# Weight tables made under the prompt attention, dense states on row halves, decay bias under the outputs: a hybrid decoder layer on one core

**Profiler page.** How to read it: one execution, slowest core, us unless ns; L and a number is a source line. 1 busy time by engine, 2 the same in 40 slices (tenths; PEclk the granted TensorE clock), 3 DMA queues, 4 the chain that set the end, 5 groups by cost and what they waited for, 6 DMA issues and landing times.

```text
span 3584.5 us, 41057 instructions
## 1 busy us (share of the span) xinstructions
PE 3131.6 (87%) x16617; PEld 2355.2 (66%) x16617; DVE 1427.8 (40%) x2271; ACT 826.1 (23%) x1181; POOL 363.5 (10%) x314
## 2 busy tenths in 40 slices
PE   5899999782537799888959999999999999999986
PEld 2566666441436455547847888888888888888865
DVE  2522112155551333334463433333444333334458
ACT  1311111130112432331143222221222222212220
POOL 1100000104400201102011000000000000000020
PEclk8999999765657898989979999999999999999998
DMA  8766667404015598874332222222222222232252
GB/s 307 212 201 197 196 197 231 115 1 46 21 26 168 199 333 313 300 294 137 95 118 65 82 83 83 83 76 92 83 83 83 83 83 83 75 91 83 82 165 70
DMA packets 239905, 477.95 MB, mean 133 GB/s; under 512 B 47619, under 2 KB 58099, under 8 KB 237979
## 3 DMA queue, kind: packets, MB, share of 16 engines
q1 hardware_dynamic: 230532, 439.83, 39.1%
q0 software_dynamic: 9184, 35.49, 3.3%
HBM read 453.87 MB, written 21.37 MB: 133 GB/s over the span
## 4 chain that ended last, share of the span: by engine, by line
PE 79%; DVE 9%; DMA 4%; ACT 3%; issue 2%; POOL 2%; SPq 1%; DVEq 0%; ACTq 0%; POOLq 0%
PE ps L294 9%; PE ps L296 9%; PE ps L295 9%; PE ps L299 8%; PE ps L301 8%; PE ps L300 8%; PE ps L303 4%; PE ps L304 4%; PE ps L1542 2%; PE ps L1476 2%; PE ps L1494 2%; PE ps L572 2%; PE ps L1527 1%; DMA adr<-in_w_ada 1%; PE ps L1011 1%
## 5 line engine op out<-in xcount | busy, mean ns | idle before, releaser
L266 DVE TENSOR_TENSOR wlo<-raw,whi 128x1024 fp32r<-128x1024 f32 x344 | 431.6, 1257 | 969.9 <-ACT whi L261 969.9
L261 ACT ACTIVATE whi<-raw 128x1024 fp32r<-128x1024 f32 x344 | 362.9, 1056 | 1247.2 <-PE ps L304 1189.2
L294 PE MATMUL ps<-xhi,whi 128*128 128x512 f32 x1408 | 554.6, 394 | 13.7 <-DVE kT L2412 4.5
L296 PE MATMUL ps<-xhi,wlo 128*128 128x512 f32 x1408 | 549.1, 390 | 0.0
L295 PE MATMUL ps<-xlo,whi 128*128 128x512 f32 x1408 | 549.0, 390 | 0.0
L299 PE MATMUL ps<-whi,rhi 128*128 128x512 f32 x960 | 376.5, 392 | 15.7 <-DVE rsm L2214 14.1
L301 PE MATMUL ps<-wlo,rhi 128*128 128x512 f32 x960 | 374.4, 390 | 0.0
L300 PE MATMUL ps<-whi,rlo 128*128 128x512 f32 x960 | 374.3, 390 | 0.0
L294 PEld LDWEIGHTS ps<-xhi,whi 128*128 128x128 f32 x1408 | 265.0, 188 | 93.5 <-issue 37.4
L296 PEld LDWEIGHTS ps<-xhi,wlo 128*128 128x128 f32 x1408 | 265.0, 188 | 56.1
L295 PEld LDWEIGHTS ps<-xlo,whi 128*128 128x128 f32 x1408 | 265.1, 188 | 53.6
(11 more groups left out here) (497 smaller groups left out, 3842.2 us busy)
## 6 DMA issues: line engine op xcount, KB each, us to landing
adr<-in_w_ada SPq DMA_DIRECT2D x159, 512.0 KB, 5.9
pg<-in_cache_k SPq DMA_DIRECT2D x128, 512.0 KB, 6.1
pg<-in_cache_v SPq DMA_DIRECT2D x128, 512.0 KB, 5.0
raw<-in_w_up SPq DMA_DIRECT2D x128, 512.0 KB, 3.7
raw<-in_w_down SPq DMA_DIRECT2D x128, 512.0 KB, 3.7
raw<-in_w_in SPq DMA_DIRECT2D x64, 512.0 KB, 5.7
raw<-in_w_ada SPq DMA_DIRECT2D x33, 512.0 KB, 7.0
raw<-in_w_o SPq DMA_DIRECT2D x32, 512.0 KB, 5.4
```

Of the source, the lines that this page charges most:

```text
L261: nc.scalar.activation(whi[gl % NW][:, :, :], raw[gl % NR][:, :, :], ACT.Copy).then_inc(S("w_hi"), 1)
L266: nc.vector.tensor_tensor(wlo[gl % NW][:, :, :], raw[gl % NR][:, :, :], whi[gl % NW][:, :, :].bitcast(F32), ALU.subtract).then_inc(S("w_lo ...
L294: nc.tensor.matmul(acc[:, :], hw[:, k2, n], hi[:, k, :], start=st, stop=False)
L296: mm = nc.tensor.matmul(acc[:, :], lw[:, k2, n], hi[:, k, :], start=False, stop=en)
```

**Starting point.**

| | before |
|---|---|
| median of 3 runs | 3576.78 us (3575.56 to 3580.83) |
| the profiled execution | 3586.2 us |
| its span | 3584.5 us |
| PE / PEld / DVE / ACT / POOL busy | 3131.6 / 2355.2 / 1427.8 / 826.1 / 363.5 us |
| mean granted TensorE clock | 0.912 of 2.4 GHz |

**Computes.**

```python
h   = LN0(x) * (1 + scale1) + shift1
q, k, v, f_logit, u = split(h @ w_in)             # 8 heads of 128; u is 1024 wide
att = forgetting attention(q, k, v, logf)         # prompt: causal; sample: 2048 cached rows by page + 8 new
ssm = S5(u)                                       # 64 groups, 16 channels, 64 complex states each
mix = concat(att, ssm) @ w_o
x   = LN1(alpha * x + (1 + gate1) * mix)
x   = LN2(alpha * x + (1 + gate2) * (relu(LN0'(x) @ w_up)^2 @ w_down))
```

**Change tried.**

- The real and the imaginary table Y and bb are all made by POOL, inside the prompt attention. For that b, c are loaded right after the parameters of that stage, c is transposed by TensorE after the turn of head 0 and copied out by ACT, and the parameter steps come earlier on DVE: exponent and angle ahead of head 0's maxima, gain after head 0, powers after head 1.
- Xn, both parts, is made by DVE alone, six instructions a step. ACT evacuates Sj and the kernel response.
- The order on TensorE is now input steps, then kernel matmuls. D u is added by a small matmul with `dd` (L1019 of the kernel after) in place of DVE's 32 additions.
- Hz is replaced by the dense Hd (128 x 64 x 72, no zeros). An output takes, for a pair, two matmuls with Mb and four on 64 rows, alternating the halves.
- The gather of logf, the prefix sums and the bias come after the scan, amid the outputs; its store and the first draw, dhi and dlo follow on POOL before the states end. The load vs, which nothing read, is gone.

The core of the diff (waits and address changes that follow from these are left out):

```diff
         def p_sp(e):
-            e.dma_start(vs[:, :], o["v_sample"][0].rearrange("b q h d -> (b q) (h d)")).then_inc(S("tok_in"), 16)
...
+            for i, n in enumerate(["c_re", "c_im"]):
+                for k in range(4):
+                    for r in range(2):
+                        e.dma_start(craw[:, i, k, r * 64:r * 64 + 64], ...).then_inc(S("c_raw"), 16)
+            for i, n in enumerate(["b_re", "b_im"]):
+                e.dma_start(bt[:, i, :, :], ...).then_inc(S("bt_in"), 16)
         def p_pool(e):
+            e.wait_ge(S("bt_in"), 32)
+            e.wait_ge(S("gain"), 1)
+            for (dst, x1, x2, op) in ((0, 0, 1, ALU.subtract), (1, 1, 0, ALU.add)):
+                own(nc.gpsimd.tensor_tensor(bb[:, dst], kr, bt[:, x1], ALU.mult))
+                own(nc.gpsimd.tensor_tensor(bbt[:, :, :], ki, bt[:, x2], ALU.mult))
+                ins = nc.gpsimd.tensor_tensor(bb[:, dst], bb[:, dst], bbt[:, :, :], op)
...
+            e.wait_ge(S("powers"), 1)
+            e.wait_ge(S("cc"), 2)
+            for i in range(2):
+                for k in range(2):
+                    nc.gpsimd.tensor_tensor(y, (cr, ci)[i], pr, ALU.mult)
+                    own(nc.gpsimd.tensor_tensor(ytmp[:, :, :, :], (ci, cr)[i], pi, ALU.mult))
+                    nc.gpsimd.tensor_tensor(y, y, ytmp[:, :, :, :], (ALU.add, ALU.subtract)[i]).then_inc(S(done), 1)
         def p_pe(e):
                 turn(h)
+                if h == 0:
+                    e.wait_ge(S("c_raw"), 256)
+                    for i in range(2):
+                        for k in range(4):
+                            mm = nc.tensor.transpose(ps[6 + i][:, k * P:k * P + P], craw[:, i, k, :], ident[:, :])
+                        mm.then_inc(S("c_T"), 1)
                 values(h)
         def p_dve(e):
             prm_rows(e)
+            prm_exp(e, own)
+            prm_angle(e, own)
...
+                if h == 0:
+                    prm_gain(e, own)
                 if h == 1:
-                    prm_exp(e, own)
-                if h == 2:
-                    prm_angle(e, own)
-                if h == 3:
-                    prm_gain(e, own)
-                if h == 4:
                     prm_powers(e, own)
         def x_part(e, own, b):
+            nc.vector.tensor_tensor(xr_, pr, br, ALU.mult)
+            nc.vector.tensor_tensor(xtmp[:, :, :, :], pi, bi, ALU.mult)
+            nc.vector.tensor_tensor(xi_, pr, bi, ALU.mult)
+            own(nc.vector.tensor_tensor(xtmp2[:, :, :, :], pi, br, ALU.mult))
+            nc.vector.tensor_tensor(xr_, xr_, xtmp[:, :, :, :], ALU.subtract).then_inc(S("X_re"), 1)
+            nc.vector.tensor_tensor(xi_, xi_, xtmp2[:, :, :, :], ALU.add).then_inc(S("X_im"), 1)
         def outputs(b):
                 for q in range(4):
-                    nc.tensor.matmul(acc, Mb[b // 2 % 3][:, g % 8, :], U[:, g, :], start=True, stop=False)
+                    for r in range(2):
+                        nc.tensor.matmul(acc[r], Mb[b % 3][:, 2 * q + r, :], U[:, 2 * gp + r, :], start=True, stop=False)
                     for i in range(2):
-                        mm = nc.tensor.matmul(acc, Y[i][:, gp, 1:T + 1, :], Hz[:, gp, i, r, :], ...)
+                        for r in range(2):
+                            rp = slice(r * 64, r * 64 + 64)
+                            mm = nc.tensor.matmul(acc[r], Y[i][rp, gp, 1:T + 1, :], Hd[rp, i, gp, :], ...)
         def s_pool(e):
+            e.indirect_dma_start(lfr[:, :, :].rearrange("p s h -> p (s h)"), None, ...)
+            nc.gpsimd.memset(one[:, :], 1.0).then_inc(S("one"), 1)
+            e.wait_ge(S("D"), B("D") + 1)
+            e.dma_start(d_d[:, :, :], pre[:, :, :]).then_inc(S("D_out"), 16)
+            e.wait_ge(S("y_acc"), 16)
+            bias(e, 0)
```

More of the change, by code:

```diff
@@ L698, in values @@
                     e.wait_ge(S("p_o"), h - 1)
+                else:
+                    e.wait_ge(S("cc"), h + 1)
                 for k in range(NT):
@@ L789, in p_act @@
                                          ACT.Copy).then_inc(S("p_T"), 1)
+                if h == 0:
+                    for i in range(2):
+                        e.wait_ge(S("c_T"), i + 1)
+                        nc.scalar.activation(cc[:, i], ps[6 + i][:, :].rearrange("p (g c) -> p g c", g=GP), ACT.Copy,
+                                             scale=(1.0, -1.0)[i]).then_inc(S("cc"), 1)
                 e.wait_ge(S("p_acc"), h + 1)
@@ L989, in s_pe @@
                 inputs(b)
-            e.wait_ge(S("Hz"), 3)
+            e.wait_ge(S("Y_re"), 2)
+            e.wait_ge(S("Y_im"), 2)
+            for b in range(8):
+                if b >= 2:
+                    e.wait_ge(S("K_ev"), b - 1)
+                for q in range(4):
+                    gp = 4 * b + q
+                    acc = ps[4 + b % 2]
+                    nc.tensor.matmul(acc[0:32, q * P:q * P + P], Kbd[:, 0, gp, :], Y[0][:, gp, 0:T, :], start=True,
+                                     stop=False)
+                    nc.tensor.matmul(acc[0:32, q * P:q * P + GC], dd[:, gp, :], eye16[:, :], start=False, stop=False,
+                                     skip_group_check=True)
+                    mm = nc.tensor.matmul(acc[0:32, q * P:q * P + P], Kbd[:, 1, gp, :], Y[1][:, gp, 0:T, :],
+                                          start=False, stop=True)
+                mm.then_inc(S("K_acc"), 1)
+            e.wait_ge(S("Hd"), 2)
             e.wait_ge(S("hs"), 1)
@@ L1027, in gates @@
                     mm.then_inc(S("glu_acc"), 1)
-            for b in range(16):
+            for b in range(8):
                 outputs(b)
-                if b % 4 == 3 and b >= 7:
-                    gates(b // 4 - 1)
+                if b == 1:
+                    e.wait_ge(S("totl"), B("totl") + 1)
+                    e.wait_ge(S("h_out"), 3)
+                    nc.tensor.matmul(ps[1][:, 0:H], later[:, :], totl[:, :], start=True, stop=True).then_inc(
+                        S("offs"), 1)
+                if b % 2 == 1 and b >= 3:
+                    gates(b // 2 - 1)
             gates(3)
@@ L1087, in exp_to @@
             V = nc.vector
-            n, r, q = (Sj[:, j, 0, :] for j in range(3))
+            n, r, q = (expw[:, j, :] for j in range(3))
             own(V.tensor_scalar(n, x, 1.0 / math.log(2.0), MAGIC, ALU.mult, ALU.add))
@@ L1159, in prm_gain @@
             own(V.tensor_tensor(KIM, KIM, T2, ALU.subtract))
-            own(V.tensor_tensor(KIM, KIM, DEN, ALU.mult))
+            V.tensor_tensor(KIM, KIM, DEN, ALU.mult).then_inc(S("gain"), 1)
+            e.wait_ge(S("gain"), 1)
         def prm_powers(e, own):
@@ L1306, in s_dve @@
                 S("h_out"), 2)
+            e.wait_ge(S("lf_in"), 16)
+            e.wait_ge(S("one"), 1)
+            for h in range(H):
+                own(V.tensor_tensor_scan(pre[:, h, :], one[:, :], lfr[:, :, h], 0.0, ALU.mult, ALU.add))
+            V.tensor_copy(totl[:, :], pre[:, :, PAGE - 1]).then_inc(S("totl"), 1)
+            e.wait_ge(S("offs"), B("offs") + 1)
+            own(V.tensor_copy(offs[:, :], ps[1][:, 0:H]))
+            V.tensor_tensor(pre[:, :, :], offs[:, :].unsqueeze(2).to_broadcast([P, H, PAGE]), pre[:, :, :],
+                            ALU.subtract).then_inc(S("D"), 1)
             for n in range(16):
@@ L1317, in s_act, with state_inputs @@
             p_done(e)
+            e.wait_ge(S("Kbd"), 1)
+            def state_inputs(b):
+                e.wait_ge(S("s_acc"), b + 1)
+                nc.scalar.activation(Sj[:, :, :, 2 * b:2 * b + 2].rearrange("p j i q -> p q i j"),
+                                     ps[b % 2][:, 0:4 * NJ].rearrange("p (q i j) -> p q i j", q=2, i=2),
+                                     ACT.Copy).then_inc(S("S_ev"), 1)
             for b in range(NX):
@@ L1441, in d_pool, with bias @@
             nc.gpsimd.tensor_tensor(cm8[:, :], cm8[:, :], cw[:, 3, :], ALU.add).then_inc(S("d_const"), 1)
[L1442 to L1455 removed]
+            for b in range(1, NB):
+                bias(e, b)
+        def bias(e, b):
+            own = owns["pool"]
+            if b:
+                e.wait_ge(S("d_lo"), b)
+            e.dma_start(draw[:, :].rearrange("h (k s) -> h k s", k=PAGES),
+                        d_d[b * PAGES:b * PAGES + PAGES].rearrange("k h s -> h k s")).then_inc(S("d_in"), 16)
+            e.wait_ge(S("d_in"), 16 * b + 16)
+            if b:
+                e.wait_ge(S("s_done"), B("s_done") + KG * b)
+            own(nc.gpsimd.tensor_copy(dhi[:, :], draw[:, :]))
+            nc.gpsimd.tensor_tensor(dlo[:, :], draw[:, :], dhi[:, :].bitcast(F32), ALU.subtract).then_inc(
+                S("d_lo"), 1)
         def d_pe(e):
             s_done(e)
[L1459 to L1460 removed]
             n = [0]
@@ L1562, in d_pe @@
             turn(0, order[0])
[L1563 to L1565 removed]
+            e.wait_ge(S("d_const"), B("d_const") + 1)
             for i in range(NG):
```

267 lines of the change are left out of this document (89 added, 178 removed).

**Effect.** The kernel now needs 2.3% less time.

| | before | after |
|---|---|---|
| median of the runs, us | 3578.81 (3575.56 to 3593.04, 4 runs) | 3501.36 (3484.88 to 3507.43, 4 runs) |
| profiled execution, us | 3586.2 | 3507.4 |
| its span, mean granted clock | 3584.5, 0.912 | 3505.6, 0.923 |

The ratio is 0.9767, 95% interval 0.9745 to 0.9789: faster by 77 us, where 79 were forecast (3498 us). A second set of four runs of the changed kernel gave 3499.47 us and 0.9779 (0.9761 to 0.9797).

What follows compares the result with a forecast made beforehand. After the prompt attention TensorE is only 0.2 to 0.7 busy, so waits bound it. +33 - 80 - 3.7 (ACT's copy) - 10 - 17 = -78 to -79 us, from 3576.8 to 3498; own range 3480 to 3520, with rivals 3455 to 3540.

Steps and rivals of the forecast that it cites:

- The tables in the attention: Prompt attention: DVE's scalings in heads 2 and 3 wait for whole POOL instructions, +32 us; with small terms +33.
- E: End of the ACT copy closing the prompt attention, 831.8 us before; forecast to move by +33 to 865.
- The two small terms of the loads: Attention: dropping the vs load, -0.6 us; issuing c and b early, 0 to +4, taken as 0.
- The states: Dense states after E: last input evacuation at E + 66 instead of 146 us, 80 us sooner; steps of 2.4 us.
- The outputs: Output matmuls: a pair takes 2.1 us against 2.56 through overlapping 64-row halves; -10 us, bounds +3 and -20.
- The bias: Between the end of the states and the first decode score: bias work made earlier, -18 us, taken as -17.
- The total: Whole kernel: -78 to -79 us, giving 3498 us as median.
- Not held up: Rival, chance 0.12: POOL does not delay the attention's scalings; E moves by 1, time 3466 us.
- costs more: Rival, chance 0.15: the port lock in the attention costs +50 us in place of +32, time 3516 us.
- the halves bring nothing: Rival, chance 0.15: 64-row halves in the outputs give 13 us less gain, time 3511 us.
- each 64-row instruction drains: Rival, chance 0.03: in the outputs each 64-row instruction drains the array, 0.61 us in place of 0.21; time 3610 us.

Runs made afterwards that it cites:

- the second trace: The changed kernel run again with nothing edited, beside other runs on one chip: 3499.47 us, ratio 0.9779 to the kernel before.
- tables after the attention: Changed kernel with POOL's twelve table instructions moved from the prompt attention to after its end: 3507.35 us.

**Why the prediction was right, and where its parts were not.**

- **The tables in the attention: +33, measured +26** (E from 831.8 to 858.0). The mechanism is as told: holds of 3.6 to 5.1 us, each ending with a POOL instruction, none from head 4 on. The size: POOL began at 744.5 and not at 748.7, as head 1's turns, which the powers follow, came 38.1 us after the first scores and not 43.6, and it ended at 799.5. So it reached two scalings of head 3 and not four: 24.2 us of hold for 32, below the 28 to 38 that the forecast allowed. The multiply's duration, taken as 4.16 us from the earlier trace rows, is 4.30. The transposes of craw cost nothing on balance, they brought a head at the 2.4 GHz level; the level fell later instead, for head 4's scores (10.8 us) and part of head 3's, so the clock took 7.7 us for 6.1. The two small terms of the loads (-0.6 for vs, 0 for c and b) can't be read: the first scores stand at 699.7 and 696.3 in the two traces of the changed kernel, at 698.6 before, and at 694.9 to 702.5 in all traces.
- **The states: -80, measured -80.8** (last evacuation at E + 65.4 instead of 146.2). U's wait ended at E + 28.5 for 27, a step is 2.33 for 2.4, the scan and hs took 54.95 for 54.9 (923.35 to 978.30), ACT's copy 3.72 for 3.7. TensorE's wait into the outputs ends at 982.1 and not 989, all of it from E. No run undoes Xn on DVE or the new order on TensorE by itself; their shares are read from the rows.
- **The outputs: -10, measured -7.3 and, in the second trace, -9.8.** The pair's 2.12 us was forecast as 2.1 from wrong parts: an overlap of 1.45 and 0.1 us for both changes. The runs show 0.85 us for the four full ones, as in the earlier trace rows, 0.85 for the eight halves, an overlap of 2, and 0.21 for each of two changes (1.24 us for six fewer, 0.82 for four fewer).
- **The bias: -17, measured -19.5** (13.1 us for 32.6). The two turns ran as one row of 64 transposes in 10.0 us, partly at the 2.4 GHz level, for 11.4.
- **The total.** To the first score it is -85.0 where -78 was forecast; behind it the profiled execution took 6.1 us more, where 0 was forecast. The instructions there are the same in all fourteen traces, and take 2398 to 2414 us in them: that is the spread of one execution, and it happened to cancel the 7 us of the terms before it. That the gain came out within 2 us of the forecast is in this part luck.
- **The rivals.** "Not held up" and "costs more" fall with the rows of the scalings, "the halves bring nothing" with the 2.12 us, "each 64-row instruction drains" with 32 of them in 3.62 us.

**What to carry to other kernels.**

Work moved to POOL under another stage is not free if DVE works from SBUF to SBUF there (here scalings, copies and products of two tiles): count the DVE instructions of that kind that fall into POOL's time and charge each up to one whole POOL instruction, or make POOL's pieces small, or let ACT do DVE's part. When a load was hidden by what a change removes, it is the next wait: here 24 us, and issuing it earlier gave 15 of them back. Matmuls on row halves pay most in long runs between the full ones: a pair took 2.56 us before, 2.12 with eight changes in four pairs, 1.92 with four and 1.81 with two, all at the 1.2 GHz level.

**What the runs showed of the hardware that I had not expected.**

- DVE's short scalings don't slow POOL, which they wait for: its instructions take 4.30 and 5.03 us beside them and 4.30 and 5.05 without. Beside DVE's products of 128x256, which follow each other at once, a multiply took up to 5.28 us (tables after the attention), and beside its instructions of 2.5 us one took 6.61.
- Eight DVE copies of 128x64, 0.94 us together, took 16.96 us beside POOL.
- Eight transposes put into a gap of 0.69 us shortened the attention by 6.2 us between two traces, through the level of TensorE's clock; taking 24 us of waits out of it gave only 16, as the level fell oftener. Which pattern of waits keeps the level up stays open: it was not varied by itself.
- Two 64-row halves of the array cost together what one matmul on 128 rows does, and a change between the two modes 0.21 us at 1.2 GHz and about 0.15 at 2.4.
